# Sparse attention on one core: counts shared with ScalarE, one count fewer, and softmax sums from a column of ones

## The chip, the cores and the metric

The kernel runs on one core of a Trainium2 chip. The metric is the time of one execution on the device in microseconds (us). Three timed runs before the change gave 6126.07, 6127.99 and 6160.35 us (median 6127.99). The names of the engines are: PE is TensorE, DVE is VectorE, ACT is ScalarE, POOL is GpSimd, SP is SyncE.

## The reference, cut to what matters

One decoder layer over 4096 prompt tokens and 64 sample tokens, with three groups of attention heads. The change touches only the prompt part of the second group, sparse attention with an indexer:

```
dots  = einsum('nthd,nsd->ntsh', qi, ki) * IDX_DIM ** -0.5          # 8 index heads
score = einsum('ntsh,nth->nts', relu(dots), wi) * IDX_HEADS ** -0.5
score = where(key <= query, score, -inf)
_, sel = top_k(score, 256)                                          # 256 keys for each query
s = q . k[sel] * HEAD_DIM ** -0.5 ;  p = softmax(s) ;  o = p . v[sel]   # 6 heads of 64, 2 key heads
```

All is fp32, and the 256 selected keys have to be the reference's own.

## The kernel before, in words

Five stages follow one another, each a block in which every engine has its own written-out program: the projection (`project_tokens`), the dilated window and the memory attention (`attend_window`), the sparse attention (`attend_sparse`), the sample tokens (`attend_sampled`) and the output projection (`project_out`). Only `attend_sparse` and a table of constants change.

`attend_sparse` works on 32 tiles of 128 queries. Tile t sees L = 128(t+1) keys, in chunks of 512. In place of gathering keys, it finds the threshold of the 256 largest scores of each query, makes a row of 0 or -1e30 from it (`bias`), and attends densely with that bias. The stage is a list of **slots** (n, g): head n of all 192 (6 for each tile), chunk g. While the heads of tile T are attended, the search for tile T+1 and the index scores of tile T+2 run beside them, spread over T's slots. "The search of tile t" below means the one that runs during tile t-1.

In a slot PE does, in this order: four transposes of an earlier head's probabilities (`turn`, L1086), the score matmul (`scores`, L1060), the slot's share of index matmuls (`index`, L1069), and the product of the turned probabilities with V (`values`, L1096). Scores and index products share a ring of four PSUM banks (`SC`): a matmul waits until the bank's user of four places before was read.

ACT does: copy the turned probabilities out (`pT_out`, L1136), scale a finished head's output (`out`, L1173), the exponentials in pieces of 1024 (`exps`, L1128, which also sum each piece), the relu of the index products (`relus`, L1145), and the passes for the search's statistics (`statistic`: a sum L1154, a sum of positive parts L1158, two sign counts L1163).

DVE does: add the bias to the scores and take the maximum (`biased`, L1213, L1219), sum the exponentials' pieces and invert (`inverse`, L1225 and L1230), add an index head into the score row X (`add_index`, L1243 and L1246), and one or more **parts** of the search (`search_parts`). The parts are dealt evenly over the slots of a tile (`parts_here`).

The search: `centre` and `begin` turn ACT's sums into a first threshold. Eight counts follow (`count`, L1281): a pass over X, cut into pieces of 1024 columns, counts the elements above the threshold, and a chain of small operations (L1287 to L1311) turns the count into the next threshold. Each link of that chain waits for the one before. After the eighth count the number above the threshold has to be 248 to 255, else the tile goes to `search_all`, a bisection of 24 passes. Then `mask` puts the counted elements out of the way (Y), `next_eight` finds the eight largest of the rest, `take` removes as many of those as are missing (L1333, a pass), and `make_bias` writes the bias (L1338, a pass). PE sums the failure flags of the 128 queries (`count_undone`, L1075) and DVE reads that sum and branches (`finish`, L1394).

Of the kernel before, what the change touches and what calls it, by code (L numbers as in the profile page):

```python
# [798 lines left out]
AIM, COUNTS, SLOW_ROUNDS = 251.5, 8, 24  # L799
# [3 lines left out]
ZS, ZP, ZC, CN, CN_JUNK = 45, 49, 53, 61, 65  # L803
# [8 lines left out]
def attend_sparse(nc, ins, outs, scr):  # L812
# [50 lines left out]

    def search_parts(t):
# [32 lines left out]
    for t in range(2, NT):  # L897
        n = len(pieces(t))
        first_step.append(first_step[-1] + 79 + SLOW_STEPS + (COUNTS + n if n > 1 else 0))
# [15 lines left out]
    with ExitStack() as ctx:  # L915
# [3 lines left out]
        def sem(name):  # L919
            return ctx.enter_context(nc.semaphore("p_" + name))  # L920

        ikT, bkT, bv = sb("ikT", [P, SEQ]), sb("bkT", [P, SEQ]), sb("bv", [P, NT, P])
# [16 lines left out]
        lparts, ljunk, lsum, linv = sb("lparts", [P, 2, 4]), sb("ljunk", [P, 4]), sb("lsum", [P, 2]), sb("linv", [P, 2])  # L939
        col = sb("col", [P, 72])  # L940
        search = sb("search", [P, NT, 6])
        signs = sb("signs", [P, 20])
# [9 lines left out]
        const_in, cleared, passed = sem("const_in"), sem("cleared"), sem("passed")  # L952
# [7 lines left out]
        exp_done, l_summed, inv_ready, p_turned, pT_ready, pv_done, o_out = (  # L960
            sem(n) for n in ("exp_done", "l_summed", "inv_ready", "p_turned", "pT_ready", "pv_done", "o_out"))
        step, stats, asked, told, picked = (sem(n) for n in ("step", "stats", "asked", "told", "picked"))
        block = ctx.enter_context(nc.Block())

        @block.gpsimd
        def _(pool):
            pool.memset(bq[:, :, :, :], 0.0).then_inc(cleared, 1)

        @block.sync
        def _(sp):  # L970
# [18 lines left out]
            def keys(g):  # L989
# [5 lines left out]
                sp.dma_start(bv[:, 8 * g:8 * g + 8, :], outs["dsa_v"][rows, :].rearrange("(t p) c -> p t c", p=P))\  # L995
# [50 lines left out]
        def _(pe):  # L1046
# [42 lines left out]
            def values(n, g):  # L1089
# [10 lines left out]
            pe.wait_ge(const_in, 128)  # L1100
            pe.wait_ge(keys_in[0], KEYS_IN[0])
# [16 lines left out]
        def _(act):  # L1118
            STATISTIC_AT = [("centre",), ("begin",), ("count", 0, 0), ("count", 1, 0)]

            def exps(n, big):
                t, p = tile_of(n), n % 2
                a, b = 1024 * big, min(1024 * (big + 1), P * (t + 1))
                if big == 0:
                    act.wait_ge(max_ready, n + 1)
                    if n >= 2:
                        act.wait_ge(inv_ready, n - 1)
                act.activation(S[:, n % 3, a:b], S[:, n % 3, a:b], ACT.Exp, scale=-1.0, bias=negm[:, p:p + 1],  # L1128
                               accum_out=lparts[:, p, big:big + 1]).then_inc(exp_done, 1)
# [35 lines left out]

            def out(n):
# [3 lines left out]
                act.wait_ge(pv_done, first_chunk[n + 1])  # L1170
                act.wait_ge(inv_ready, n + 1)
                h = n % HEADS
                act.activation(o[:, t % 2, h * HD:(h + 1) * HD], OP[p][:, 0:HD], ACT.Copy, scale=linv[:, p:p + 1])\  # L1173
# [6 lines left out]
            for s, (n, g) in enumerate(in_order):  # L1180
# [7 lines left out]
                for part in parts_here(n, g):  # L1188
                    if part in STATISTIC_AT:
                        statistic(n // HEADS + 1, STATISTIC_AT.index(part))  # L1190
            for s in range(len(in_order) - 2, len(in_order)):
# [3 lines left out]
        def _(dve):  # L1195
# [26 lines left out]
            def inverse(n):  # L1222
                p, pieces = n % 2, first_exp[n + 1] - first_exp[n]
                dve.wait_ge(exp_done, first_exp[n + 1])
                dve.tensor_scalar(ljunk[:, 0:pieces], lparts[:, p, 0:pieces], 1.0, None, ALU.mult, ALU.add,  # L1225
                                  accum_out=lsum[:, p:p + 1]).then_inc(l_summed, 1)
                if n >= 2:
                    dve.wait_ge(o_out, n - 1)
                dve.wait_ge(l_summed, n + 1)
                dve.reciprocal(linv[:, p:p + 1], lsum[:, p:p + 1]).then_inc(inv_ready, 1)  # L1230
# [47 lines left out]
            def count(t, k, i):  # L1278
                a, w = pieces(t)[i]
                n = len(pieces(t))  # L1280
# [994 lines left out]
```

## Time and profile before

| | us |
|---|---|
| median of the timed runs | 6127.99 |
| the profiled execution, its own time | 6119.83 |
| its span in the profile | 6118.1 |
| sparse stage, first PE work to last search tile | 2187.5 to 5161.6 |

The profile is of one execution. A row of busy time counts an engine's instructions, not its waits. The sparse stage is read here in four stretches, cut where the search of a tile ends (the small read at L1394): up to the search of tile 7 (one piece of up to 1024 columns for each count), of tiles 8 to 15 (two pieces), 16 to 23 (three) and 24 to 31 (four).

### The profile page before, as it was taken

The numbers are of one execution on the slowest core, as the hardware profiler recorded it, in microseconds if no ns is written. First come the engines' busy times: TensorE is split into PE (matmuls) and PEld (weight loads), VectorE is DVE, ScalarE is ACT, GpSimd is POOL, SyncE is SP. The second block draws the span as 40 slices with busy tenths as digits, with TensorE's granted clock in tenths as the row PEclk, the third lists the DMA queues.
The fourth block names the chain that finished last, engine by engine and source line by source line (L and its number), as shares of the span: only waits on it lengthen the run. The fifth ranks groups of instructions, "written<-read, shape, count | busy, mean of one in ns | idle before, by whom it ended". The sixth has DMA issues, their size and how long they took to land. (4 is left out here: it accounts for less than half of the span.)

```text
span 6118.1 us, 79836 instructions
## 1 busy us (share of the span) xinstructions
PE 5635.8 (92%) x25717; PEld 3515.1 (57%) x25717; DVE 3684.4 (60%) x10857; ACT 2850.2 (47%) x6064; POOL 109.7 (2%) x188
## 2 busy tenths in 40 slices
PE   9999999998999967788898999999999999896998
PEld 4555555554899944455555655666566667543443
DVE  2111111111676758888888888888888887363554
ACT  1222222222666734455656666666666665321332
POOL 0000000000201100000000000000000000000000
PEclk9999999999999988899999999999999999998999
DMA  4111111112411131111000000000000000313443
GB/s 143 48 59 48 59 48 55 50 48 78 128 53 45 37 103 31 37 30 30 13 12 8 7 13 7 7 7 11 9 7 7 3 4 4 106 57 130 162 151 122
DMA packets 221335, 301.94 MB, mean 49 GB/s; under 512 B 38179, under 2 KB 176995, under 8 KB 220835
## 3 DMA queue, kind: packets, MB, share of 16 engines
q1 hardware_dynamic: 208594, 256.79, 13.1%
q0 software_dynamic: 12368, 40.71, 1.8%
q8 instruction: 170, 2.79, 0.2%
q14 instruction: 203, 1.66, 0.1%
HBM read 189.92 MB, written 120.08 MB: 51 GB/s over the span
## 5 line engine op out<-in xcount | busy, mean ns | idle before, releaser
L429 PE MATMUL t_zp<-t_w,t_xT 128*128 128x456 f32 (+1 forms) x3696 | 1410.8, 541 | 6.7 <-DVE t_w L363 6.0
L1069 PE MATMUL p_SC<-p_ikT,p_iq 128*128 128x512 f32 (+3 forms) x2272 | 1096.7, 586 | 253.5 <-DVE p_mc L1213 251.1
L1096 PEld LDWEIGHTS p_OP<-p_bv,p_PT 128*128 128x128 f32 x6336 | 863.5, 197 | 383.5 <-issue 335.9
L429 PEld LDWEIGHTS t_zp<-t_w,t_xT 128*128 128x128 f32 x3696 | 695.5, 190 | 661.8 <-issue 653.9
L1145 ACT ACTIVATE p_relu<-p_SC 128x512 f32<-128x512 f32 (+3 forms) x1136 | 629.3, 564 | 607.4 <-PE p_SC L1069 494.3
L1069 PEld LDWEIGHTS p_SC<-p_ikT,p_iq 128*128 128x128 f32 x2272 | 417.7, 196 | 824.3 <-DVE p_mc L1213 468.5
L1060 PE MATMUL p_SC<-p_bkT,p_bq 128*128 128x512 f32 (+3 forms) x1728 | 853.5, 576 | 24.8 <-DVE p_mc L1213 24.5
L1096 PE MATMUL p_OP<-p_bv,p_PT 128*128 128x64 f32 x6336 | 830.2, 274 | 9.8 <-ACT p_PT L1136 9.7
L1136 ACT ACTIVATE p_PT<-p_TP 128x512 f32<-128x512 f32 (+3 forms) x864 | 485.0, 562 | 478.9 <-PE p_TP L1086 477.7
L1281 DVE TENSOR_SCALAR_CACHE_REDUCE p_Y<-p_X,p_col 128x1024 bf16<-128x1024 f32 (+7 forms) x624 | 686.4, 1104 | 1.7 <-issue 0.2
L231 ACT ACTIVATE t_z<-t_zp,t_rstd 128x456 f32<-128x456 f32 (+1 forms) x231 | 146.6, 635 | 1131.1 <-PE t_zp L429 1131.1
L1246 DVE SCALAR_TENSOR_TENSOR p_X<-p_relu,p_iw,p_X 128x1024 f32<-128x1024 f32 (+7 forms) x546 | 608.2, 1114 | 85.3 <-ACT p_relu L1145 78.9
L1213 DVE CUSTOM_DVE_ANT_0 p_S<-p_SC,p_bias 128x512 f32<-128x512 f32 (+3 forms) x864 | 555.7, 644 | 169.9 <-PE p_SC L1060 106.0
L1128 ACT ACTIVATE p_S<-p_S,p_negm 128x1024 f32<-128x1024 f32 (+7 forms) x480 | 477.4, 995 | 127.7 <-DVE p_mjunk L1219 85.8
L1086 PE MATMUL p_TP<-p_ident,p_S 128*128 128x128 f32 x3168 | 510.6, 281 | 17.8 <-ACT p_S L1128 17.7
L2152 PE MATMUL f_zp<-f_w,f_mixT 128*128 128x512 f32 x1056 | 463.1, 597 | 0.0
L771 ACT ACTIVATE w_S<-w_S,w_o 128x256 f32<-128x256 f32 (+1 forms) x704 | 336.3, 478 | 196.5 <-DVE w_o L732 196.3
L1086 PEld LDWEIGHTS p_TP<-p_ident,p_S 128*128 128x128 f32 x3168 | 397.1, 161 | 26.2 <-ACT p_S L1128 19.6
L349 DVE COPY t_qT<-t_tp 128x512 f32<-128x512 f32 (+1 forms) x132 | 80.7, 653 | 488.1 <-PE t_tp L419 488.0
L2152 PEld LDWEIGHTS f_zp<-f_w,f_mixT 128*128 128x128 f32 x1056 | 200.6, 193 | 240.0 <-issue 240.0
L1060 PEld LDWEIGHTS p_SC<-p_bkT,p_bq 128*128 128x128 f32 x1728 | 271.7, 198 | 31.3 <-DVE p_mc L1213 27.0
L732 DVE CUSTOM_DVE_ANT_0 w_S<-w_SC,w_band 128x256 f32<-128x256 f32 (+1 forms) x576 | 196.3, 390 | 153.2 <-PE w_SC L662 152.9
(247 smaller groups left out, 5173.8 us busy)
## 6 DMA issues: line engine op xcount, KB each, us to landing
scr_qkT<-t_qT SPq DMA_DIRECT2D x33, 960.0 KB, 3.7
scr_part<-w_o POOLq DMA_DIRECT2D x96, 198.0 KB, 2.2
f_part<-scr_part SPq DMA_DIRECT2D x32, 594.0 KB, 4.6
t_x<-in_x_prompt SPq DMA_DIRECT2D x32, 512.0 KB, 3.8
f_gate<-scr_gate SPq DMA_DIRECT2D x32, 512.0 KB, 7.2
f_x<-in_x_prompt SPq DMA_DIRECT2D x32, 512.0 KB, 3.5
out_y_p<-f_y POOLq DMA_DIRECT2D x32, 512.0 KB, 6.6
p_iq<-scr_qkT SPq DMA_DIRECT2D x120, 128.0 KB, 2.9
```

The costliest lines, as they stand in the source:

```text
L429: mm = pe.matmul(bank(u, p, c)[:, 0:n], xT[:, p, k, :], w[:, k, a:a + n], start=(k == 0), stop=(k == KD - 1))
L1060: pe.matmul(bank(ring["B", n, g])[:, 0:w], bq[:, t % 2, n % HEADS, :], bkT[:, 512 * g:512 * g + w], start=True, stop=True).then_inc(s_read ...
L1069: pe.matmul(bank(ring["I", t, k])[:, 0:w], iq[:, t % 2, h, :], ikT[:, 512 * c:512 * c + w], start=True, stop=True).then_inc(s_ready, 1)
L1086: mm = pe.transpose(TP[m % 2][:, b, :], S[:, n % 3, c0:c0 + P], ident[:, :])
L1096: mm = pe.matmul(OP[n % 2][:, 0:HD], PT[:, m % 2, b, :], bv[:, 4 * g + b, s * HD:(s + 1) * HD], start=(g == 0 and b == 0), stop=(last and ...
L1128: act.activation(S[:, n % 3, a:b], S[:, n % 3, a:b], ACT.Exp, scale=-1.0, bias=negm[:, p:p + 1], accum_out=lparts[:, p, big:big + 1]).then ...
L1136: act.activation(PT[:, m % 2, 0:nb, :], TP[m % 2][:, 0:nb, :], ACT.Copy).then_inc(pT_ready, 1)
L1145: act.activation(relu[:, j % 3, 512 * (c % 2):512 * (c % 2) + w], SC[r % 4][:, 0:w], ACT.Relu, scale=0.5)\
L1213: dve.tensor_tensor_reduce(S[:, n % 3, cols], SC[r % 4][:, 0:w], bias[:, cols], -SCALE, -FAR, ALU.add, ALU.min, mc[:, p, g:g + 1]).then_in ...
L1246: dve.scalar_tensor_tensor(x, r, w, x, ALU.mult, ALU.add).then_inc(idx_added, 1)
L1281: passed_ = dve.tensor_scalar(G[:, a:a + w], X[:, t % 2, a:a + w], c(W + 1), None, ALU.is_gt, ALU.add, accum_out=c(CN + i) if n > 1 else c ...
L2152: mm = pe.matmul(zp[2 * p + i][:, :], mixT[:, p, k * P:(k + 1) * P], w[:, k, i * 512:(i + 1) * 512], start=(k == 0), stop=(k == KD - 1))
```

## The change

- The search has seven counts in place of eight, aims at 252.5 in place of 251.5, and takes its third threshold from a secant through the first two counts.
- For six of the seven counts, half of the pieces (rounded down: `lent`) are counted by ACT with a Sign pass that sums; DVE counts the rest, waits for ACT's, and adds up with weights 1 and 0.5.
- The bias comes from the value of the 256th largest: `take` picks that value out of the eight and counts how many lie above it, which is also the new test of failure; `make_bias` compares X with it. The removing pass over Y goes, and the flag for PE comes out of `take`, no longer out of the last count.
- V gets a column of ones on each side, the product with V has 65 columns in place of 64, and its extra column is the softmax sum. The exponentials no longer sum, DVE inverts that column straight out of PSUM, and does so in the slot in which ACT scales the head's output, two slots after the head's last chunk is turned.

```diff
-AIM, COUNTS, SLOW_ROUNDS = 251.5, 8, 24
+AIM, COUNTS, SLOW_ROUNDS = 252.5, 7, 24
...
+    def lent(t):
+        return len(pieces(t)) // 2
...
-        return ([("centre",), ("begin",)] + [("count", k, i) for k in range(COUNTS) for i in cut]
+        return ([("centre",), ("begin",)]
+                + [("count", k, i) for k in range(COUNTS) for i in cut if k == COUNTS - 1 or i < len(cut) - lent(t)]
                 + [("mask", i) for i in cut] + [("eight", i) for i in cut] + [("take",), ("bias",)])
...
-                    mm = pe.matmul(OP[n % 2][:, 0:HD], PT[:, m % 2, b, :], bv[:, 4 * g + b, s * HD:(s + 1) * HD],
+                    mm = pe.matmul(OP[n % 2][:, 0:HD + 1], PT[:, m % 2, b, :],
+                                   bv[:, 4 * g + b, s * (HD + 1):(s + 1) * (HD + 1)],
...
-                    if n >= 2:
-                        act.wait_ge(inv_ready, n - 1)
-                act.activation(S[:, n % 3, a:b], S[:, n % 3, a:b], ACT.Exp, scale=-1.0, bias=negm[:, p:p + 1],
-                               accum_out=lparts[:, p, big:big + 1]).then_inc(exp_done, 1)
+                act.activation(S[:, n % 3, a:b], S[:, n % 3, a:b], ACT.Exp, scale=-1.0, bias=negm[:, p:p + 1])\
+                    .then_inc(exp_done, 1)
...
+            def count(t, k, i):
+                a, w = pieces(t)[i]
+                act.wait_ge(step, first_step[t] + 3 + sum(count_steps(t, j) for j in range(k)))
+                act.activation(G[:, a:a + w], X[:, t % 2, a:a + w], ACT.Sign, bias=col[:, W:W + 1],
+                               accum_out=col[:, CN + i:CN + i + 1]).then_inc(counted, 1)
...
             def inverse(n):
-                p, pieces = n % 2, first_exp[n + 1] - first_exp[n]
-                dve.wait_ge(exp_done, first_exp[n + 1])
-                dve.tensor_scalar(ljunk[:, 0:pieces], lparts[:, p, 0:pieces], 1.0, None, ALU.mult, ALU.add,
-                                  accum_out=lsum[:, p:p + 1]).then_inc(l_summed, 1)
+                p = n % 2
+                at = HD if n % HEADS // 3 else 0
+                dve.wait_ge(pv_done, first_chunk[n + 1])
...
-                dve.reciprocal(linv[:, p:p + 1], lsum[:, p:p + 1]).then_inc(inv_ready, 1)
+                dve.reciprocal(linv[:, p:p + 1], OP[p][:, at:at + 1]).then_inc(inv_ready, 1)
...
-                if i < n - 1:
+                if i < own - 1:
                     return
                 link(passed_)
-                if n > 1:
+                if own < n:
+                    dve.wait_ge(counted, counted_before(t, k))
+                    signed = sum(w for a, w in pieces(t)[own:])
+                    link(dve.tensor_tensor_reduce(c(CN_JUNK, n), c(CN, n), signs[:, 22 - own:22 - own + n], 1.0,
+                                                  signed / 2, ALU.mult, ALU.add, c(CNT)))
...
-                link(dve.tensor_scalar(c(PEN, 2), c(W + 2, 2), 0.0, 1.0e30, ALU.is_lt, ALU.mult))
-                link(dve.tensor_tensor(c(W2, 4)...
+                link(dve.scalar_tensor_tensor(c(W2, 4)...
...
             def take(t):
-                L = P * (t + 1)
-                link(dve.tensor_tensor(vals[:, :], vals[:, :], top8[:, :], ALU.add))
-                link(dve.match_replace(Y[:, 0:L], vals[:, :], Y[:, 0:L], FAR))
+                link(dve.tensor_tensor_reduce(pick[:, :], vals[:, :], top8[:, :], 1.0, 0.0, ALU.mult, ALU.add, c(KTH)))
+                link(dve.tensor_scalar(pick[:, 0:7], top8[:, 0:7], c(KTH), None, ALU.is_gt, ALU.add, accum_out=c(RK)))
+                link(dve.tensor_scalar(c(BAD), c(RK), c(CNT), float(TOPK), ALU.add, ALU.not_equal))
+                dve.sem_inc(asked, 1)
...
-                link(dve.tensor_scalar(bias[:, 0:L], Y[:, 0:L], -2.9e38, NEG, ALU.is_gt, ALU.mult))
+                link(dve.tensor_scalar(bias[:, 0:L], X[:, t % 2, 0:L], c(KTH), NEG, ALU.is_le, ALU.mult))
```

Two places of the written-out order show what moves. On ACT, from the start of the search of tile 28 (L = 3712; the statistics passes are the ones of that width), before:

```order
L1154 ACTIVATE p_Y,p_col<-p_X 128x3712
L1158 ACTIVATE p_Y,p_col<-p_X,p_col 128x3712
L1136 ACTIVATE p_PT<-p_TP 128x512
L1173 ACTIVATE p_o<-p_OP,p_linv 128x64
L1145 ACTIVATE p_relu<-p_SC 128x512 x2
L1163 ACTIVATE p_Y,p_col<-p_X,p_signs 128x3712
L1136 ACTIVATE p_PT<-p_TP 128x512
L1128 ACTIVATE p_S,p_lparts<-p_S,p_negm 128x1024
```

and with the change:

```order
L1171 ACTIVATE p_Y,p_col<-p_X 128x3712
L1153 ACTIVATE p_PT<-p_TP 128x512
L1197 ACTIVATE p_o<-p_OP,p_linv 128x64
L1162 ACTIVATE p_relu<-p_SC 128x512 x2
L1175 ACTIVATE p_Y,p_col<-p_X,p_col 128x3712
L1153 ACTIVATE p_PT<-p_TP 128x512
L1145 ACTIVATE p_S<-p_S,p_negm 128x1024
L1162 ACTIVATE p_relu<-p_SC 128x512
L1180 ACTIVATE p_Y,p_col<-p_X,p_signs 128x3712
L1187 ACTIVATE p_Y,p_col<-p_X,p_col 128x1024
L1153 ACTIVATE p_PT<-p_TP 128x512
```

The two sums of the statistics stand a slot apart now, since there are fewer parts to deal out, and a lent count (L1187) stands behind the sign pass, with the next copy of turned probabilities behind both.

On DVE, the first count of the same tile (the two ISA rows are the biased maximum and its read-out, L1281 the count's pieces), before:

```order
L1213 ISA p_S,p_mc<-p_SC,p_bias 128x512
L1213 ISA p_mc 128x1
L1281 TENSOR_SCALAR p_Y,p_col<-p_X,p_col 128x640
L1287 TENSOR_SCALAR p_col<-p_col 128x4
L1294 SCALAR_TENSOR_TENSOR p_col<-p_col,p_signs 128x2
L1297 TENSOR_TENSOR p_col<-p_col 128x1
L1298 TENSOR_SCALAR p_col<-p_col 128x2
L1299 TENSOR_TENSOR p_col<-p_col 128x4
L1302 TENSOR_TENSOR p_col<-p_col 128x4
L1306 SCALAR_TENSOR_TENSOR p_col<-p_search,p_col 128x2
```

and with the change:

```order
L1242 ISA p_S,p_mc<-p_SC,p_bias 128x512
L1242 ISA p_mc 128x1
L1313 TENSOR_SCALAR p_Y,p_col<-p_X,p_col 128x1024
L1321 ISA p_col<-p_col,p_signs 128x4
L1321 ISA p_col 128x1
L1327 SCALAR_TENSOR_TENSOR p_col<-p_col,p_signs 128x2
L1330 TENSOR_TENSOR p_col<-p_col 128x1
L1331 SCALAR_TENSOR_TENSOR p_col<-p_col 128x4
L1334 TENSOR_TENSOR p_col<-p_col 128x4
L1338 TENSOR_SCALAR p_col<-p_col 128x1
L1339 SCALAR_TENSOR_TENSOR p_col<-p_search,p_col 128x2
```

DVE's last piece is now the second of four, and the sum at L1321 is the instruction that waits for ACT's two pieces.

## Rows read from the trace of the kernel before

**Rows 1.** Page, part 1: busy time, share of the span and instructions of each engine.

```profile
PE 5635.8 (92%) x25717; PEld 3515.1 (57%) x25717; DVE 3684.4 (60%) x10857; ACT 2850.2 (47%) x6064; POOL 109.7 (2%) x188
```

**Rows 2.** Busy time by stretch of the sparse stage (length, engines, PE clock, DMA).

```profile
2187.50:2494.75 307.25, 219.90 (x826) 133.87 (x827) 240.38 (x953) 131.84 (x330) 0.00 (x0) 0.83 0.20 52
2494.75:3109.83 615.08, 523.85 (x2418) 326.13 (x2417) 538.66 (x1720) 350.21 (x684) 0.00 (x0) 0.96 0.09 26
3109.83:4005.76 895.93, 832.22 (x4019) 528.22 (x4019) 785.23 (x2121) 561.96 (x1003) 0.00 (x0) 0.98 0.03 9
4005.76:5161.59 1155.83, 1091.28 (x5489) 721.16 (x5488) 992.54 (x2481) 738.20 (x1254) 0.00 (x0) 0.98 0.02 7
```

**Rows 3.** Waits, first stretch (total us, times, longest), then one row per later stretch.

```profile
PE p_SC L1069 <- DVE p_mc L1213: 56.7, 19, 5.6
...
PE p_OP L1103 <- DMA p_bv<-out_dsa_v: 22.2, 1, 22.2
...
PE p_SC L1069 <- DVE p_mc L1213: 87.6, 71, 3.8
...
PE p_SC L1069 <- DVE p_mc L1213: 57.1, 62, 3.4
...
PE p_SC L1069 <- DVE p_mc L1213: 49.8, 34, 4.8
```

**Rows 4.** Timeline, last tile, without search or index (start, length): two slots.

```profile
5196.77 1.00 PE L1096 MATMUL p_OP<-p_bv,p_PT 128*128 128x64 f32 x8
...
5198.91 1.00 PE L1096 MATMUL p_OP<-p_bv,p_PT 128*128 128x64 f32 x8
```

**Rows 5.** Instructions by shape: DVE's counts (busy us, mean ns | idle before).

```profile
L1281 DVE TENSOR_SCALAR_CACHE_REDUCE p_Y<-p_X,p_col 128x1024 bf16<-128x1024 f32 x416 | 528.9, 1273 | 1.1 <-issue 0.2
...
L1281 DVE TENSOR_SCALAR_CACHE_REDUCE p_Y<-p_X,p_col 128x128 bf16<-128x128 f32 x24 | 8.2, 341 | 0.0
```

**Rows 6.** Instructions by shape: the removing pass, longest and shortest; the bias pass.

```profile
L1333 DVE MATCH_REPLACE8 p_Y<-p_vals,p_Y 128x4096 f32<-128x4096 f32 x1 | 4.4, 4408 | 0.0
...
L1338 DVE TENSOR_SCALAR p_bias<-p_Y 128x2176 bf16<-128x2176 f32 x1 | 1.3, 1286 | 0.0
...
L1333 DVE MATCH_REPLACE8 p_Y<-p_vals,p_Y 128x384 f32<-128x384 f32 x1 | 0.5, 542 | 0.0
```

**Rows 7.** Timeline: two neighbouring links of the chain between counts.

```profile
4611.77 0.16 DVE L1294 SCALAR_TENSOR_TENSOR p_col<-p_col,p_signs 128x2 f32<-128x2 f32 x1
4611.97 0.17 DVE L1298 TENSOR_SCALAR p_col<-p_col 128x2 f32<-128x2 f32 x1
```

**Rows 8.** Instructions by shape: summing and inverting, and a read out of PSUM.

```profile
L1230 DVE RECIPROCAL p_linv<-p_lsum 128x1 f32<-128x1 f32 x189 | 31.0, 164 | 20.3 <-DVE p_ljunk L1225 0.9
...
L1225 DVE DVE_READ_ACCUMULATOR p_ljunk<-p_lparts 128x1 f32 x189 | 15.7, 83 | 2.0 <-issue 2.0
...
L1225 DVE TENSOR_SCALAR_CACHE_REDUCE p_ljunk<-p_lparts 128x4 f32<-128x4 f32 x45 | 6.8, 152 | 0.0
...
L1394 DVE CAST p_undone<-p_SC 1x1 int32<-1x1 f32 x30 | 4.4, 146 | 5.2 <-DVE p_bias L1338 4.3 <-PE p_SC L1069 0.5 <-PE p_SC L1060 0.3
```

**Rows 9.** Instructions by shape, ACT: read-outs of the exponentials' sums, and sign passes.

```profile
L1128 ACT ACTIVATION_READ_ACCUMULATOR p_S<-p_S,p_negm 128x1 f32 x470 | 91.0, 194 | 0.0
...
L1163 ACT ACTIVATE p_Y<-p_X,p_signs 128x1024 bf16<-128x1024 f32 x2 | 2.3, 1172 | 0.0
L1163 ACT ACTIVATE p_Y<-p_X,p_signs 128x512 bf16<-128x512 f32 x2 | 1.5, 732 | 0.9 <-DVE p_col L1260 0.9
```

**Rows 10.** Timeline in the search of tile 28: a sign pass and PE's next wait.

```profile
4599.19 3.38 ACT L1163 ACTIVATE p_Y<-p_X,p_signs 128x3712 bf16<-128x3712 f32 x1
...
4603.68 0.66 PE L1086 MATMUL p_TP<-p_ident,p_S 128*128 128x128 f32 x4 [1.36 <-ACT p_S L1128]
```

**Rows 11.** Instructions by shape, PE: products with V.

```profile
L1096 PE MATMUL p_OP<-p_bv,p_PT 128*128 128x64 f32 x6096 | 800.0, 274 | 9.8 <-ACT p_PT L1136 9.7
```

**Rows 12.** Waits, last stretch: DVE for a statistics pass on ACT.

```profile
DVE p_X L1256 <- ACT p_Y L1158: 24.9, 8, 3.6
```

More of the change, by code:

```diff
@@ L862, in pieces, with count_steps, counted_before @@
         return spans(0, P * (t + 1), PIECE)
+    def lent(t):
+        return len(pieces(t)) // 2
+    def count_steps(t, k):
+        return 4 + (len(pieces(t)) > 1) + {0: 2, 1: 12}.get(k, 4)
+    def counted_before(t, k):
+        return sum(lent(u) * (COUNTS - 1) for u in range(2, t)) + lent(t) * (k + 1)
     def search_parts(t):
         cut = range(len(pieces(t)))
-        return ([("centre",), ("begin",)] + [("count", k, i) for k in range(COUNTS) for i in cut]
+        return ([("centre",), ("begin",)]
+                + [("count", k, i) for k in range(COUNTS) for i in cut if k == COUNTS - 1 or i < len(cut) - lent(t)]
                 + [("mask", i) for i in cut] + [("eight", i) for i in cut] + [("take",), ("bias",)])
@@ L898, in attend_sparse @@
         n = len(pieces(t))
-        first_step.append(first_step[-1] + 79 + SLOW_STEPS + (COUNTS + n if n > 1 else 0))
+        whole = n > 1
+        first_step.append(first_step[-1] + 3 + sum(count_steps(t, k) for k in range(COUNTS - 1)) + 1 + whole
+                          + n + 1 + whole + 5 + SLOW_STEPS)
     ring, ring_users = {}, []
@@ L967, in _ @@
             pool.memset(bq[:, :, :, :], 0.0).then_inc(cleared, 1)
+            for at in (0, P + 1):
+                pool.memset(bv[:, :, at:at + 1], 1.0).then_inc(ones_set, 1)
         @block.sync
@@ L1190, in _ @@
                         statistic(n // HEADS + 1, STATISTIC_AT.index(part))
+                for part in parts_here(n, g):
+                    if part[0] == "count" and part[1] < COUNTS - 1 and part[2] < lent(n // HEADS + 1):
+                        t = n // HEADS + 1
+                        count(t, part[1], len(pieces(t)) - lent(t) + part[2])
             for s in range(len(in_order) - 2, len(in_order)):
@@ L1305, in count @@
                 if k == 0:
+                    link(dve.tensor_scalar(c(FIRST), c(W + 2), 0.25, None, ALU.add))
                     link(dve.scalar_tensor_tensor(c(W, 2), search[:, t, 2:4], c(DEV), c(W, 2), ALU.mult, ALU.add))
+                elif k == 1:
+                    link(dve.tensor_tensor(c(DIFF), c(FIRST), c(W + 2), ALU.subtract))
+                    link(dve.reciprocal(c(RS), c(DIFF)))
+                    link(dve.scalar_tensor_tensor(c(ST), c(DEV), search[:, t, 3:4], c(W + 2), ALU.mult, ALU.mult))
+                    link(dve.scalar_tensor_tensor(c(UNDER), c(ST), c(RS), c(W + 1), ALU.mult, ALU.add))
+                    link(dve.scalar_tensor_tensor(c(ST), c(V), -1.0, c(UNDER), ALU.mult, ALU.max))
+                    link(dve.scalar_tensor_tensor(c(W, 2), c(ST).to_broadcast([P, 2]), c(V + 1), signs[:, 0:2],
+                                                  ALU.min, ALU.mult))
                 else:
@@ L1410, in _ @@
             dve.wait_ge(passed, 1)
-            for n in range(NH + LOOK):
-                for g in range(slots_of(n)):
-                    if n < NH and g < n_chunks(tile_of(n)):
-                        biased(n, g)
-                    if g == 0 and n >= LOOK:
-                        inverse(n - LOOK)
-                    for t, k in index_share(n, g):
-                        add_index(t, k)
-                    for i in parts_here(n, g):
-                        part(n // HEADS + 1, *i)
-                    if ends_here(n, g):
-                        finish(n // HEADS + 1)
-                    if (n, g) == slots[0][-1]:
-                        all_seen()
+            for s, (n, g) in enumerate(in_order):
+                inverse_if_last(turned_at(s - 2))
+                if n < NH and g < n_chunks(tile_of(n)):
+                    biased(n, g)
+                for t, k in index_share(n, g):
+                    add_index(t, k)
+                for i in parts_here(n, g):
+                    part(n // HEADS + 1, *i)
+                if ends_here(n, g):
+                    finish(n // HEADS + 1)
+                if (n, g) == slots[0][-1]:
+                    all_seen()
+            for s in range(len(in_order) - 2, len(in_order)):
+                inverse_if_last(turned_at(s))
 def attend_sampled(nc, ins, outs, scr):
```

47 lines of the change are left out of this document (25 added, 22 removed).

## The prediction, on record before the changed kernel ran

> **What bounds it now.** I read the page's first part, then the busy time by stretch, then the waits of each stretch, then timelines. The page shows PE busy for 92% of the span, far ahead of DVE and ACT [rows 1], but that is an average over five stages, and only the sparse stage changes. The stretches of that stage show two engines that press on each other [rows 2]. In the first, DVE is busier than PE (240 against 220 us of 307). From the second on PE leads, by little and then by more: 539 against 524, 785 against 832, 993 against 1091. PE's idle time is the length less its busy time: 87, 91, 64 and 65 us. The waits say whose fault that is [rows 3]: 22 us of the first is the load of the first keys, which the change leaves alone, and most of the rest is index matmuls that wait for a bank which DVE's biased maximum has not yet read (57, 88, 57 and 50 us). So PE is the resource that sets the pace, and DVE, when it is behind, is what holds it up. Where DVE has little to do, in the last tile, PE's slot takes 2.14 us with no gap [rows 4]. What can be won is PE's idle time, 307 − 22 = 285 us, and something of PE's clock, which was 0.83 in the first stretch and 0.96 to 0.98 later [rows 2].
>
> **What DVE loses.** A count's piece costs 0.34 us at 128 columns and 1.27 at 1024 [rows 5], straight in between, so 0.81 on average over the eight last-piece widths.
> - One whole count goes. First stretch: six passes of 384 to 1024 columns, 5.6 us. Second: 8 × 1.27 + 8 × 0.81 = 16.6. Third, with two full pieces: 26.8. Fourth, three: 37.0.
> - Lent pieces, six times a tile: the last one in the second and third stretch, 6 × 8 × 0.81 = 38.7 each, and the last two in the fourth, 6 × 8 × (1.27 + 0.81) = 99.8.
> - The removing pass costs 0.54 us at 384 columns and 4.41 at 4096 [rows 6], straight in between: 5.3, 14.5, 23.0 and 31.5 us.
> - The chain has 12 links fewer in a tile with one piece and 13 in the others (an eighth count's worth, the joined pair in each count, less the new ones of the secant and of `take`). A link takes 0.20 us from start to start [rows 7]: 6 × 2.4 = 14.4 us, then 20.8 for each eight tiles.
> - The sum before each inversion (0.15 us and 0.08 for its read-out [rows 8]) goes: 42 heads in the first stretch, 10 us, then 48 in each, 11 us.
>
> Together 36, 102, 121 and 201 us. DVE would be busy for 204, 437, 664 and 792 us.
>
> **What DVE gains.** The inversion reads PSUM. The small read out of PSUM took 146 ns and the inversion out of SBUF 164 [rows 8], so nothing is added. (The Trainium skill, "VectorE: DVE Perf Modes", section "The TRN2 errata", has a fixed part of 120 cycles for PSUM and 58 for SBUF sources. By that, as an estimate, 192 inversions would cost DVE 12 us more; these rows do not show it.) `make_bias` compares with a column in place of a constant; same shape, no term. Its pass of 2176 columns, the average, takes 1.29 us [rows 6]; at a counting pass's rate it would be 2.7, so the bounds are 0 and 30 × 1.4 = 42 us of DVE. A counting pass also sums, this one does not, so I take 0.
>
> **ACT.** A sign pass takes 0.73 us at 512 and 1.17 at 1024 columns [rows 9], so 0.78 at the average last piece and about 0.1 more with its read-out, half of which overlaps. That adds 48 × 0.88 = 42 us in the second and third stretch and 42 + 48 × 1.27 = 103 in the fourth. The read-outs of the exponentials' sums, 0.19 us each [rows 9], go: 96, 144 and 192 of them, 18, 27 and 36 us. ACT's busy time goes from 350 to 374, 562 to 577, 738 to 805: well below PE's. So a count costs ACT about what it costs DVE.
>
> **PE.** The product with V has 65 columns. One of them takes 274 ns [rows 11], but overlaps its neighbours: eight take 1.00 us [rows 4]. If all of that grows by 1/64, the 6336 of them cost 792 × 1.00 / 64 = 12 us more; if none does, nothing. Part of it is the loading of weights, which does not grow, so I take 5.
>
> **New order and new waits.** The inversion comes at the top of slot s, and PE has finished the product at the end of slot s−1, before it turns and scores slot s, so DVE would wait for these scores anyway. ACT's scaling now waits until DVE has finished the whole slot before; it has the time in which PE scores and indexes the slot, since ACT's next work, the relu, needs that. A lent count makes ACT wait for the threshold of the count before, with the next `pT_out` behind it and PE's products behind that; DVE in turn waits for ACT's pieces at the sum. In the search of tiles 24 to 31, 28 parts lie over up to 48 slots, so a threshold is mostly one slot old when ACT wants it. In tiles 8 to 15, with 16 parts over 12 to 24 slots, two counts can share a slot and ACT then stands through a chain. The failure flag leaves DVE later than before (after `take`), but still a slot or so before PE asks.
>
> **The sum.** How much of PE's idle time goes? Setting each stretch's idle share beside the ratio of DVE's to PE's busy time gives 23% at 1.09 (without the 22 us), 15% at 1.03, 7% at 0.94 and 6% at 0.91 [rows 2]. The ratios become 0.93, 0.83, 0.80 and 0.73. In the first stretch about 7% of 230 us of other work is left, some 20 of 65: 45 won. In the second I leave 26 of 91: 65 won. In the last two, much of what is left comes from ACT's long statistics passes, which stay: a 3.4 us sign pass cost PE 1.36 us [rows 10], DVE waits 3.1 us for one in each late tile [rows 12], and lent counts now stand behind two of them. So half in the third, 32 of 64, and 25 of 65 in the fourth. That is 167 us. A full clock throughout would shorten PE's busy time by at most 0.17 × 220 + 0.04 × 524 + 0.02 × (832 + 1091) = 97 us [rows 2]; the clock is lowest where PE idles most, so a fifth of it, 20, may return with two thirds of the idle time gone, and the ends are 0 and 97. 167 + 20 − 5 = 182. From the profiled execution's 6119.8 us that gives 5938; the median of the runs is 8 us above that execution, so I say **5940**.
>
> **Rivals.**
> 1. PE alone is left. All 285 us and half of the clock's 97 return: 6120 − 333 = 5787, and anything up to about 5850. For it: DVE falls to three quarters of PE's load. Against: ACT's long passes and DVE's waits for them stay. Chance 0.10.
> 2. Shared waits stay. DVE gets freer but then only waits longer for ACT's statistics, scalings and counts; only the first two stretches gain, half of what I give them, with nothing of the clock: 6120 − 55 = 6065, up to 6110. For it: rows 10 and 12. Chance 0.13.
> 3. The hand-over turns on PE (the other side). Place: the 144 lent counts (six in each of 24 tiles), where ACT stands before a threshold with `pT_out` behind. Price: a count of 1.27 us and a chain of 7 to 16 links of 0.2 us that DVE has yet to do, 2.7 to 4.5 us, of which the ring of four banks hides some; at 2.5 us of PE's time for each it is 360 us, and 6120 − 182 + 360 = 6298. It decides from 182/144 = 1.26 us each. Against: PE's wait behind a 3.4 us pass was 1.36, and most thresholds are a slot old. Chance 0.06.
> 4. The change doesn't do what it says: seven counts do not find the rank for some query, and its tile goes through 24 passes. At an average tile of 2176 columns a pass is about 2.6 us and two links 0.4, so 72 us and some ten passes more, about 97 us for each tile; two tiles take the gain away (6134), three are slower. Carried through in arithmetic on the reference's own inputs, the seven thresholds of the diff leave no query of the 30 tiles without its rank, and the old eight leave none. Chance 0.03.
> 5. ACT counts dearly and becomes a second bound. If a lent pass cost three times DVE's price, ACT would be busy for 562 − 27 + 116 = 651 and 738 − 36 + 299 = 1001 us in the last two stretches, its jams would grow with that, and they would gain nothing: 5938 + 57 = 5995. Against: ACT's 1172 ns stands beside DVE's 1273 at the same width [rows 5, 9]. Chance 0.02. (The Trainium skill, "ScalarE: Activation LUTs", section "Rules for kernel authors", keeps max, min and add on VectorE, up to about three times as fast per element. It speaks of bf16, and these rows, fp32 with a sum, show no such ratio.)
>
> My forecast has the remaining 0.66, with 5850 to 6050 as its own range: below, 60 more of the idle time and 30 more of the clock; above, half of the 167 missing with nothing of the clock.
>
> About 1%, 61 us, is what a measurement of this kernel can tell from no change. Below 6067 lie the forecast, rival 1, half of rival 2, rival 5 and a little of rival 4: 0.84. Within 1%: the rest of rival 2 and a mild form of rivals 3 and 4: 0.10. Slower: 0.06. The range from **5850 to 6075** leaves out most of rival 1, half of rival 2 and rivals 3 and 4.
>
> **What would show it.** In the changed profile: no removing pass, 7 × 30 chains, counts of DVE down from 624 pieces to 354, and 192 new sign passes of ACT near 0.98 us on average. PE's waits for the biased maximum at the index matmul fall from 251 us in all to about 110, most of them in the first two stretches, whose lengths fall to some 255 and 540 us; the third and fourth become about 860 and 1130. Busy DVE in the four stretches near 204, 437, 664 and 792. PE's clock rises in the first. The 65-column product keeps its 1.00 us for eight. Wrong would be: rows of the 24-pass search; ACT idle before the lent counts or the scalings for over a microsecond each with PE idle beside it (rival 3); PE idle unchanged in the last two stretches with DVE idle far up (rival 2).

## The result and the profile after

The changed kernel takes 6075.9 us (median of five runs, 6073.2 to 6080.4) beside 6126.5 for the kernel before (five runs, 6117.6 to 6160.4): a ratio of 0.9912 [0.9886, 0.9938]. It is faster by 50 us. The forecast was 5940, so less than a third of the gain came, and the time lies 1 us above the range. The profiled execution took 6080.4 us.

Part 1 of the page after, to be read beside [rows 1]:

```profile
PE 5649.1 (93%) x25717; PEld 3527.0 (58%) x25717; DVE 3305.4 (54%) x9525; ACT 2938.6 (48%) x5968; POOL 109.9 (2%) x190
```

The same four stretches as [rows 2], cut where the search of tiles 7, 15, 23 and 31 ends (length, then busy PE, weight loads, DVE, ACT and POOL, PE's clock, DMA):

```profile
2187.50:2478.44 290.94, 213.69 (x827) 131.07 (x828) 213.42 (x788) 124.97 (x290) 0.00 (x0) 0.85 0.21 56
2478.44:3054.57 576.13, 515.39 (x2418) 332.01 (x2417) 455.86 (x1384) 372.12 (x690) 0.00 (x0) 0.94 0.10 28
3054.57:3931.01 876.44, 820.86 (x4018) 527.48 (x4017) 686.59 (x1769) 576.63 (x962) 0.00 (x0) 0.99 0.03 9
3931.01:5076.66 1145.65, 1083.56 (x5481) 713.76 (x5480) 821.80 (x2017) 798.63 (x1258) 0.00 (x0) 0.98 0.02 7
```

They are 16, 39, 20 and 10 us shorter, 85 in all. PE's idle time (length less busy) is 77, 61, 56 and 62 us, after 87, 91, 64 and 65: 51 us won where 167 were forecast. PE's busy time fell by 34 in all.

The waits of the sparse stage after (us in total, times, longest): PE's two, which answer to [rows 3] taken over all four stretches; ACT's longest one; and DVE's wait for the relus in the last stretch alone.

```profile
PE p_SC L1086 <- DVE p_mc L1242: 166.7, 114, 5.5
PE p_TP L1103 <- ACT p_S L1145: 47.7, 16, 6.7
...
ACT p_o L1197 <- DVE p_linv L1257: 343.2, 146, 8.4
...
DVE p_X L1277 <- ACT p_relu L1162: 146.9, 146, 4.0
```

Two of these waits before, over the same stretches (lines of the kernel before):

```profile
PE p_TP L1086 <- ACT p_S L1128: 17.7, 8, 5.7
...
DVE p_X L1246 <- ACT p_relu L1145: 50.0, 63, 2.5
```

PE waits less for the biased maximum (167 us after 251), but 48 for ACT's exponentials, which was 18 before. ACT's scaling, L1197, now stands 343 us before DVE's inversion. DVE in turn waits 147 us for relus in the last stretch, where it was 50: two engines that wait for each other.

One such place in the search of tile 28 (timeline; start, length, and in brackets the idle time and what ended it):

```profile
4528.91 1.27 DVE L1313 TENSOR_SCALAR_CACHE_REDUCE p_Y<-p_X,p_col 128x1024 bf16<-128x1024 f32 x1
...
4530.23 0.17 DVE L1321 CUSTOM_DVE_ANT_0 p_col<-p_col,p_signs 128x4 f32<-128x4 f32 x1
...
4533.40 0.22 DVE L1346 SCALAR_TENSOR_TENSOR p_col<-p_col,p_signs 128x2 f32<-128x2 f32 x1
4533.65 0.17 DVE L1257 RECIPROCAL p_linv<-p_OP 128x1 f32<-128x1 f32 x1
...
4533.86 0.31 ACT L1197 ACTIVATE p_o<-p_OP,p_linv 128x64 f32<-128x64 f32 x1 [4.88 <-DVE p_linv L1257]
4534.07 0.59 ACT L1162 ACTIVATE p_relu<-p_SC 128x512 f32<-128x512 f32 x1
...
4534.48 1.12 PE L1086 MATMUL p_SC<-p_ikT,p_iq 128*128 128x512 f32 x2 [1.71 <-DVE p_mc L1242]
4534.55 1.15 ACT L1187 ACTIVATE p_Y<-p_X,p_col 128x1024 bf16<-128x1024 f32 x1
...
4536.16 1.15 ACT L1145 ACTIVATE p_S<-p_S,p_negm 128x1024 f32<-128x1024 f32 x1
4537.20 1.08 ACT L1162 ACTIVATE p_relu<-p_SC 128x512 f32<-128x512 f32 x2
...
4537.83 1.29 DVE L1277 SCALAR_TENSOR_TENSOR p_X<-p_relu,p_iw,p_X 128x1024 f32<-128x1024 f32 x1 [1.60 <-ACT p_relu L1162]
```

DVE runs a count's piece and the whole chain behind it, 4.7 us, and only then inverts. ACT stood idle for it for 4.88 us; the relu behind it in ACT's order, whose input was there, follows only at 4534.07. Then come a lent count, a copy and exponentials ahead of the next relus, and DVE waits 1.60 us for those.

**After the stage.** Its last scaling began at 5281.6 before and begins at 5198.2 after, 83 us earlier. The sampled stage (from that start to the first product of the output projection) then takes 332.4 us after 295.4, and the output projection (from there to the start of its last product) 533.8 after 527.1. That makes 83.4 − 37.0 − 6.7 = 39.7, the difference of the two spans. The first 100 us of the sampled stage, before and then after (columns as above):

```profile
5281.60:5331.60 50.00, 35.71 (x146) 16.62 (x147) 12.62 (x26) 9.50 (x23) 3.22 (x5) 0.86 0.88 304
5331.60:5381.60 50.00, 35.88 (x140) 16.05 (x139) 41.68 (x125) 8.18 (x32) 0.00 (x0) 0.86 0.08 28
```

```profile
5198.20:5248.20 50.00, 35.91 (x87) 14.93 (x88) 7.84 (x12) 5.28 (x13) 3.22 (x5) 0.53 0.89 307
5248.20:5298.20 50.00, 47.31 (x109) 18.20 (x108) 15.74 (x42) 6.18 (x17) 0.00 (x0) 0.53 0.04 14
```

The granted clock is 0.86 before and 0.53 after, near the lower of its two levels, in a stage whose code didn't change.

### The profile page after: what moved, and what is told of

The parts are those of the page before. It is cut to its first block and busy times, and to the rows that moved or that the text cites. A ratio compares the mean times of both kernels' runs of the same rounds, so it can differ in the third digit from the quotient of the medians.

```text
span 6078.4 us, 78080 instructions
## 1 busy us (share of the span) xinstructions
PE 5649.1 (93%) x25717; PEld 3527.0 (58%) x25717; DVE 3305.4 (54%) x9525; ACT 2938.6 (48%) x5968; POOL 109.9 (2%) x190
## 5 line engine op out<-in xcount | busy, mean ns | idle before, releaser
L1113 PE MATMUL p_OP<-p_bv,p_PT 128*128 128x65 f32 x6336 | 825.2, 272 | 16.9 <-ACT p_PT L1153 16.5
L1313 DVE TENSOR_SCALAR_CACHE_REDUCE p_Y<-p_X,p_col 128x1024 bf16<-128x1024 f32 (+6 forms) x354 | 425.8, 1203 | 0.6
```

The source lines that it names most:

```text
L1113: mm = pe.matmul(OP[n % 2][:, 0:HD + 1], PT[:, m % 2, b, :], bv[:, 4 * g + b, s * (HD + 1):(s + 1) * (HD + 1)], start=(g == 0 and b == 0), ...
L1313: passed_ = dve.tensor_scalar(G[:, a:a + w], X[:, t % 2, a:a + w], c(W + 1), None, ALU.is_gt, ALU.add, accum_out=c(CN + i) if n > 1 else c ...
```

## The experiments

Each time is the median of four runs (ten for the kernel before with the matmuls), set against the changed kernel's 6075.9. "End" is the start of the last scaling of the sparse stage in the profile; the stretches are those of above. Where the stage's code is the same, two profiles' ends lie 9 us apart (changed, matmuls), 6 (the kernel before without and with matmuls) or 0.2 (the two with the scaling behind). The runs were on several chips. The kernel before's faster group has a median of 6126 to 6129 us on three of them and of 6140 on the one of "scaling behind + matmuls" and of the scaling between, so up to some 12 us between two times can be the chip. The stretches are the surer measure: those of the two with the scaling behind, on two of these chips, agree within 0.2 us.

| kernel | us | stretches | end | sampled stage |
|---|---|---|---|---|
| changed | 6075.9 | 291, 576, 876, 1146 | 5198.2 | 332.4 |
| matmuls | 6038.4 | 287, 572, 873, 1148 | 5189.3 | 297.7 |
| scaling behind | 6038.5 | 271, 562, 866, 1146 | 5154.5 | 332.3 |
| scaling behind + matmuls | 5997.0 | 272, 562, 866, 1146 | 5154.7 | 294.3 |
| nothing lent | 6064.1 | 291, 580, 871, 1129 | 5179.9 | 330.8 |
| old sums | 6016.7 | 276, 565, 863, 1149 | 5163.0 | 300.7 |
| the three: behind, nothing lent, matmuls | 5965.1 | 272, 564, 851, 1121 | 5117.6 | 294.3 |

**Clock of the next stage.** Matmuls in the idle time at its head:

```diff
+            pe.wait_ge(warm, 1)
+            for _ in range(12):
+                pe.matmul(OP[0][:, :], kT[:, 1, 0:P], kT[:, 1, 0:512], start=True, stop=True)
             pe.wait_ge(idx_in, IDX_IN)
...
+            dve.memset(kT[:, 1, 0:512], 1.0).then_inc(warm, 1)
```

> The changed kernel, with 12 matmuls of 512 columns on a tile of ones at the head of the sample-token stage, while PE there waits 14 us for its first keys. Theory of the clock: after the changed kernel's sparse stage PE goes on at half clock for some 85 us of the next stage (products of 512 columns by 64 rows at twice the time), which costs 37 us; with PE at work in the wait it comes out of it at the full clock, the stage falls from 332 to about 295 us, and the time from 6076 to about 6040. Rival: the stage is longer for another reason (its loads, the pages), the matmuls are only more work: 332 us again, 6076 to 6080.

6038.4 us (6035.0 to 6040.5), ratio to the kernel before 0.9855 [0.9839, 0.9872]: 37.5 less than the changed kernel. The two stretches of its sampled stage that answer to the ones above:

```profile
5189.30:5239.30 50.00, 45.63 (x169) 20.56 (x170) 12.94 (x28) 9.01 (x22) 3.23 (x5) 0.97 0.87 295
5239.30:5289.30 50.00, 35.89 (x139) 15.95 (x137) 41.09 (x124) 8.67 (x32) 0.00 (x0) 0.83 0.10 37
```

The clock was the cause. The same edit on the kernel before:

> The kernel before with only the twelve matmuls at the head of the sampled stage. Theory, the half clock in that stage belongs to how PE came out of the sparse stage in the changed kernel, and the kernel before has full clock there: no change to 10 us faster, 6116 to 6130. Rival, the kernel before also loses clock in the sampled stage in many of its runs: 20 to 37 us faster.

6130.5 us (ten runs, 6114 to 6137), ratio 0.9962 [0.9937, 0.9987]. Runs of the kernel before lie in two groups over all chips, 6117 to 6145 and 6159 to 6174 us. On this chip six of 13 were in the lower group, and with the matmuls ten of ten: 37 us, or nothing, by the group. No run of the upper group was profiled, so that it is the half clock is an inference; for it speaks the mean granted clock of a whole run, 0.960 to 0.962 in the upper group and 0.965 to 0.970 in the lower. Both kernels with the matmuls: 6130.5 − 6038.4 = 92 us of gain.

**ACT's scaling**, `out_if_last`, moved behind the exponentials and relus of its slot:

```diff
-                out_if_last(turned_at(s - 2))
                 if 1 <= n <= NH and g % 2 == 0 and g < n_chunks(tile_of(n - 1)):
                     exps(n - 1, g // 2)
                 for t, k in index_share(n, g):
                     relus(t, k)
+                out_if_last(turned_at(s - 2))
```

> The changed kernel, with ACT's scaling of a finished head put behind the exponentials and relus of its slot, no longer ahead of them. Theory of the order: ACT stood 345 us at the scaling, waiting for DVE's inversion, with exponentials and relus behind it; now these go first. PE's waits for exponentials in the first stretch (42 us) go, those for the biased maximum in the other three (56, 47, 39 us) fall by a third to a half; the sparse stage is 60 to 90 us shorter. Rival, ACT's long passes: the scaling only uses time that ACT has to spare, the stage stays within 15 us of the changed kernel's.

6038.5 us, ratio 0.9855 [0.9839, 0.9872]; the stage ends 44 earlier. That is less than the 60 expected, but ACT's wait for the inversion falls from 343 to 143 us and PE's for the exponentials in the first stretch from 42 to 9. PE's waits for the biased maximum in the other three stretches fall to 50, 38 and 34 us, by a tenth to a fifth and not by a third to a half. The last stretch gains nothing: PE's idle time there falls from 62 to 56 us, and its busy time grows by as much. With the scaling between the two, in the combination of three edits:

> The combination with the scaling between the slot's exponentials and its relus, in place of behind both. It tells which of ACT's next works the wait held. Theory, the exponentials, since PE's transposes of the next head need them and they need nothing of this slot: the first stretch stays near 272 and the time near 5965 to 5980. Rival, the relus, which free the banks of the index products and feed DVE: most of the 43 us comes back, 5995 to 6010, with DVE's waits for the relus up.

6005.6 us, ratio 0.9775 [0.9742, 0.9809]. Beside the combination's 5965.1, 40 us are back, and the first stretch is 281: the rival held for the larger part, the relus. With nothing lent, the whole way from in front to behind is worth 62 (6064.1 less the 37 of the matmuls, an estimate, to 5965.1), so about 22 are left for the exponentials. The ends of the stage say the same without an estimate: 5179.9, 5159.4 and 5117.6 for the scaling in front, between and behind. The wait with the scaling between, and with it behind:

```profile
ACT p_o L1197 <- DVE p_linv L1257: 383.5, 163, 7.8
```

```profile
ACT p_o L1197 <- DVE p_linv L1257: 138.1, 93, 6.4
```

PE's wait for the exponentials is 11 and 9 us in these two, so that part is settled by either place. Next, DVE's side of the hand-over: the inversion behind the biased maximum, in the combination.

```diff
-                inverse_if_last(turned_at(s - 2))
                 if n < NH and g < n_chunks(tile_of(n)):
                     biased(n, g)
+                inverse_if_last(turned_at(s - 2))
```

> The combination (scaling behind the relus, no pieces lent, twelve matmuls; 5965.1) with DVE's inversion placed behind the biased maximum of its slot in place of ahead of it. Theory, the inversion ahead of the biased maximum holds the ring of banks by its 0.17 us and its wait for the product: PE's waits for the biased maximum at the index matmuls (33, 49, 35 and 34 us by stretch) shrink by a quarter, and the time falls by 10 to 30, to 5935 to 5955. Rival, DVE has to wait for these scores anyhow and ACT then gets its inversion later: the same within 8 us, or up to 15 slower.

5997.0 us, ratio 0.9763 [0.9717, 0.9809]: 32 slower than the combination, with the end of the stage 30 later. The theory fell, and the rival's 15 was too little: ACT's wait grew from 138 to 217 us, and PE's clock in the last three stretches was 0.95, 0.98 and 0.98 where the combination has 0.96, 0.99 and 0.99. PE idles 12 us more and is busy 19 more. And the combination without any hand-over, DVE scaling out of PSUM itself (ACT's scaling goes, not shown):

```diff
+                t, h = tile_of(n), n % HEADS
+                to = 0 if h // 3 else 1
...
                 dve.reciprocal(linv[:, p:p + 1], OP[p][:, at:at + 1]).then_inc(inv_ready, 1)
+                dve.wait_ge(inv_ready, n + 1)
+                dve.tensor_scalar(o[:, t % 2, h * HD:(h + 1) * HD], OP[p][:, to:to + HD], linv[:, p:p + 1], None,
+                                  ALU.mult).then_inc(o_out, 1)
```

> The changed kernel with no pieces lent, the twelve matmuls, and the scaling of a finished head moved from ACT to DVE, right behind the inversion (a 64-column multiply out of PSUM). ACT then waits for no inversion at all and loses 192 x 0.31 = 60 us; DVE gains 192 x about 0.45 with the hand-over between the two, 86 us. Theory, what the column of ones cost is the wait of ACT behind DVE's chain, of which the combination still has some 143 us: 10 to 25 us below the combination, near 5960. Rival, DVE's longer stretch before the biased maximum holds the ring of banks instead: the same as the combination or up to 30 slower, most of it in the first two stretches.

5994.6 us, ratio 0.9739 [0.9698, 0.9779]: 29 slower than the combination, as the rival had it. DVE is 49 us busier over the four stretches, and PE's wait for the biased maximum at the index products in the second grows from 49 to 64.

**The old sums**, back to exponentials that sum and an inversion from those sums:

```diff
-                act.activation(S[:, n % 3, a:b], S[:, n % 3, a:b], ACT.Exp, scale=-1.0, bias=negm[:, p:p + 1])\
-                    .then_inc(exp_done, 1)
+                    if n >= 2:
+                        act.wait_ge(inv_ready, n - 1)
+                act.activation(S[:, n % 3, a:b], S[:, n % 3, a:b], ACT.Exp, scale=-1.0, bias=negm[:, p:p + 1],
+                               accum_out=lparts[:, p, big:big + 1]).then_inc(exp_done, 1)
...
-                inverse_if_last(turned_at(s - 2))
...
+                if g == 0 and n >= LOOK:
+                    inverse(n - LOOK)
```

> The changed kernel with the softmax sums the old way: the exponentials sum, DVE adds the pieces and inverts two heads behind, the product has 64 columns. DVE and ACT are some 45 and 90 us busier. Theory of the order: ACT's wait at the scaling (345 us) is gone, and in spite of the extra work the sparse stage is 40 to 80 us shorter than the changed kernel's, most of it in the first stretch. Rival: the old sums cost what they cost, the stage gets 10 to 40 us longer.

Ratio 0.9833 [0.9805, 0.9861]; the stage ends 35 us earlier than with the column of ones, though ACT has its read-outs again: below the 40 to 80 of the theory, with 15 of it in the first stretch, and against the rival's sign. Three runs took 6013 to 6018 us (mean clock 0.969 or 0.970) and one 6045.7 (0.963); the profiled one, of the three, had the full clock in the next stage. With nothing lent and the matmuls besides, the search's part of the change is alone:

> Only the search's part of the change: seven counts, the secant, the selection by value; no pieces lent, the exponentials' sums and the inversion as in the kernel before; with the twelve matmuls at the head of the sampled stage. Theory, the column of ones costs through ACT's late scaling, and lending through the jam on ACT, and the search's part gains alone: the old sums gave 5163.0 as the end of the sparse stage with pieces lent; without lending 18 to 36 less, 5127 to 5145, and a time of 5975 to 5995. Rival, DVE's 1.27-us pieces that come back and the sums' 33 us make DVE bind again in the first two stretches: 5160 or later, above 6005.

6000.8 us, ratio 0.9771 [0.9725, 0.9817]; end 5150.2. It is 130 us below the kernel before with the matmuls, more than the whole change gave (92), and 36 above the combination: the column of ones is worth that much when ACT's scaling stands behind its other work. The time lies between what the theory and the rival expected.

**The lent counts.** None:

```diff
     def lent(t):

-        return len(pieces(t)) // 2
+        return 0
```

> The changed kernel with all pieces of all counts on DVE, none lent to ACT. DVE is then some 180 us busier and ACT 200 us less. Theory of the order: DVE's slots grow, so ACT waits longer at the scaling, and the sparse stage gets 40 to 100 us longer. Rival, ACT's long passes and the counts behind them hold PE: the last two stretches (876 and 1146 us) get no longer, or shorter by up to 20 us.

6064.1 us, ratio 0.9897 [0.9881, 0.9914]: 12 less, with DVE 149 us busier in the four stretches. The theory fell, and the rival held: the last two stretches are 5 and 17 us shorter. So lending costs, though 12 us alone is little beside the 9 between two profiles of one code. A place of it in the changed kernel, search of tile 28:

```profile
4516.64 3.47 ACT L1180 ACTIVATE p_Y<-p_X,p_signs 128x3712 bf16<-128x3712 f32 x1
...
4520.01 1.23 ACT L1187 ACTIVATE p_Y<-p_X,p_col 128x1024 bf16<-128x1024 f32 x1
...
4521.14 0.57 ACT L1153 ACTIVATE p_PT<-p_TP 128x384 f32<-128x384 f32 x1
4521.51 0.70 ACT L1145 ACTIVATE p_S<-p_S,p_negm 128x384 f32<-128x384 f32 x1
...
4522.26 1.11 PE L1103 MATMUL p_TP<-p_ident,p_S 128*128 128x128 f32 x4 [2.52 <-ACT p_S L1145]
```

PE waits 2.52 us behind a sign pass and a lent count; [rows 10] had 1.36 behind the sign pass alone. All three edits together:

> The changed kernel with three edits at once: ACT's scaling placed after the exponentials and relus of its slot, no pieces lent, and twelve 512-column matmuls on a tile of ones at the head of the sampled stage. Apart they gave 43 (sparse stage 5198.2 to 5154.5), 18 (5179.9) and 37 us (sampled stage 332.4 to 297.7). Theory, three separate causes: they add up, 6075.9 - 43 - 18 - 37 = 5978, sparse stage end near 5137, sampled stage near 298. Rival, the first two are one jam on ACT (the scaling waits because the lent counts delay ACT and DVE): then only the larger of the two counts, 5995, stage end near 5155.

5965.1 us (5962.3 to 5970.7), ratio 0.9694 [0.9653, 0.9734]: better than either kernel, and 13 below what three separate causes were expected to give. To see whether that is lending's price or luck, the scaling behind and the matmuls, with the pieces lent:

> Scaling behind the exponentials and relus, with the twelve matmuls, and the pieces lent as in the change: beside the combination (5965.1) it differs by the lending alone, beside the run with the twelve matmuls alone (6038.4) by the place of the scaling alone. Theory, lending costs 36 us once the scaling is out of the way, most of it in the last two stretches: 5995 to 6006. Rival, it costs the 12 to 18 us that it cost with the scaling in front, and the combination was lucky by the rest: 5977 to 5985.

5997.0 us, ratio 0.9759 [0.9726, 0.9792]. Lending costs 32 us once the scaling is out of the way, about what the theory said (37 by the stretches of the two profiles: 14 and 25 in the last two, −2 in the second), and the place of the scaling is worth 41. Of the 37, 18 are PE's idle time; the other 19 are PE's busy time, at a granted clock of 0.95, 0.99 and 0.98 in the last three stretches with lending and 0.96, 0.99 and 0.99 without. Last, the combination with its long sign passes cut to 128 columns:

```diff
-                    act.activation(GE[:, 0:L], X[:, t % 2, 0:L], ACT.Sign, bias=signs[:, 12 + 2 * i:13 + 2 * i],
+                    act.activation(GE[:, 0:P], X[:, t % 2, 0:P], ACT.Sign, bias=signs[:, 12 + 2 * i:13 + 2 * i],
...
-                link(dve.tensor_scalar(c(ZP, 4), c(ZS, 4), 0.0, 1.0e30, ALU.is_lt, ALU.mult))
+                link(dve.tensor_scalar(c(ZP, 4), c(ZS, 4), 1.0e30, 1.0e30, ALU.is_lt, ALU.mult))
...
-                link(dve.tensor_scalar(c(BAD), c(RK), c(CNT), float(TOPK), ALU.add, ALU.not_equal))
+                link(dve.tensor_scalar(c(BAD), c(RK), c(CNT), -1.0, ALU.add, ALU.is_equal))
```

> The combination of the run before, with ACT's two sign passes of the search's statistics cut to 128 columns in every tile; their two counts are not used, and the flag that sends a tile to the slow search is never raised, so this kernel leaves a part of the search out. ACT loses 3.4 us twice in a tile of the last stretch (some 50 us there, 37 in the third). Theory, what is left of PE's idle time in the last two stretches comes from turned probabilities behind long passes: the third and fourth stretch get 10 to 20 us shorter each, total 20 to 45 below the combination. Rival, PE there waits for DVE's biased maximum, and the passes are hidden: less than 10 us.

5944.4 us, ratio 0.9664 [0.9623, 0.9704]: 21 less, the low end of the theory. The fourth stretch loses 25 us and the third 2, where 10 to 20 each were expected.

## Why the prediction was wrong, point by point

- **What DVE loses: right in kind, a fifth too much.** Busy 213, 456, 687 and 822 us; said 204, 437, 664 and 792, at most 5% off. But the loss itself is 379 us where 460 were forecast. Added up one by one, DVE's instructions got 463 us shorter; neighbours overlap, as a pass and its read-out do, and the busy time counts an overlap once. The 354 counting pieces and 192 sign passes are there.
- **What DVE gains and ACT: right.** Two groups by shape of the changed kernel: the inversion out of PSUM, and the widest lent count (count, busy us, mean ns):

```profile
L1257 DVE RECIPROCAL p_linv<-p_OP 128x1 f32<-128x1 f32 x192 | 31.7, 165 | 33.4 <-PE p_OP L1113 22.2 <-DVEq L1445 5.2 <-DVE p_col L1374 1.7
...
L1187 ACT ACTIVATE p_Y<-p_X,p_col 128x1024 bf16<-128x1024 f32 x66 | 76.0, 1152 | 16.1 <-DVE p_col L1346 8.5 <-DVE p_col L1352 7.6
```

  165 ns beside 164 out of SBUF [rows 8]. (The larger fixed part for PSUM in the Trainium skill, "VectorE: DVE Perf Modes", section "The TRN2 errata", doesn't show here.) ACT is busy for 372, 577 and 799 us, said 374, 577 and 805. The bias pass takes 1.35 us at 2176 columns, 0.06 more than [rows 6].
- **PE: right.** Eight products of 65 columns still take 1.00 us.
- **New order and new waits: this step failed.** It said of the scaling that ACT "has the time in which PE scores and indexes the slot, since ACT's next work, the relu, needs that". That compared the wait with the usual slot, not with one in which DVE has a count and a chain of up to 17 links, 4.7 us. And ACT's next work doesn't always need the slot: exponentials need only an earlier head's maximum, and when DVE is that late the relu's input is already there. The place of the scaling costs 41 us. Of lent counts it asked whether their threshold would be there, and it mostly is: they wait some 73 us in all. What they cost is ACT's time ahead of the next copies, exponentials and relus, 12 us as the change stands and 32 with the scaling out of the way (with it out of the way, DVE waits 265 us for relus over the four stretches with lent counts and 151 without). The sum did say that lent counts stand behind two of the sign passes, but gave that no price of its own.
- **The sum's rule: mis-sized too.** It read PE's idle time off the ratio of DVE's to PE's work. With the scaling behind and the pieces lent, PE idles 66, 52, 45 and 56 us, so 88 of 307 are won; in the combination, where both jams (the scaling in front, the lent counts) are out but DVE is 141 us busier than in the changed kernel, 67, 53, 36 and 45 us: 106 won, not 167. There PE's busy time falls by 60, where 20 of the clock were allowed. The stretches get 166 us shorter, so 182 was near for a change without the two jams, by two wrong parts that make up for each other.
- **Outside the sum:** 37 us of half clock in the stage behind, which it never looked at. The 50 us of the result set a kernel before that ran four times of five in its lower group against a changed kernel that has the half clock in all its runs; 92 is the gain with the matmuls in both. Taken in this order, the 37, the 41 of the scaling's place and the 32 of the lent counts lead from the changed kernel to the combination.
- **Rivals.** The time fell into the second one's band (6065 to 6110), whose "shared waits stay" is what the profile shows: the first two stretches gained 55, half of what I gave them. Its "nothing of the clock" and "only the first two" do not hold: the stage gained 83, and 37 went elsewhere. So the time is in that band in part by luck. The sign that was given for the third came: ACT is idle for 2.4 us on average before 146 scalings. It has its place for the lent counts right (ACT ahead of the copy) and its price wrong: lending costs 12 to 32 us over 144 counts, 0.1 to 0.2 each, not the 1.26 from which it decides. The slow search never ran. The fifth was right to doubt ACT, but not for a dear pass: 1152 ns beside DVE's 1274.

What stays open: why the last stretch gains nothing from the scaling's place while pieces are lent, and how much of the 32 us of the inversion's place is order and how much the lower clock.

## What to carry to other kernels

Where an engine that works through its list in order, as ACT does here, gets a new wait, look for the longest stretch that the engine it waits for can have in front, not the usual one, and put the waiting instruction behind all work that is ready without it. Moving work to a less busy engine costs if what queues behind it there feeds the bound; busy shares do not tell that. And read the stage behind the one that was changed: with a few matmuls at its head, 37 us came back.

## What was not expected of the hardware

The sampled stage begins with the same 14.29 us of PE waiting for a DMA in both profiles, after PE was busy at a granted clock of 1.00, and in both the clock falls to 0.50 in that wait. In the kernel before it is back at 1.00 within 6 us of PE's next work; in the changed kernel it stays at 0.50 for 80 us, most of them with PE busy without a gap. Over the first 100 us that is 0.86 and 0.53, and all five runs of the changed kernel have a mean clock of 0.961 to 0.963. The rows don't tell what decided it; with twelve matmuls inside that wait, the stage took 293 to 300 us in all nine profiles that have them.
